# Adding squares over channel tiles on VectorE before the product with ones

**Trace summary.** One profiled execution on the slowest core, in us unless ns is written; L12 is line 12 of the kernel. 1 busy time (PEld: TensorE's weight loads), 2 busy tenths in 40 slices (PEclk: granted clock), 3 DMA queues, 4 the chain that ended last, 5 costly groups with the idle time before them and its releaser, 6 DMA issues.

```text
span 284.8 us, 9032 instructions; the slowest of 8 cores (279.4 to 284.8 us)
## 1 busy us (share of the span) xinstructions
PE 256.8 (90%) x4015; PEld 238.4 (84%) x4015; DVE 142.3 (50%) x304; ACT 89.7 (32%) x193; POOL 8.0 (3%) x33
## 2 busy tenths in 40 slices
PE   0699999999999989999979999984899999999981
PEld 0589999899999989999968889883789999999950
DVE  1693726897747479467974711203133334433332
ACT  3682522723212144122363321202230332222241
POOL 8101000000000000000000000000000000000000
PEclk9999999997999999999999999997598888888886
DMA  6997769859998622678804749989998898988911
GB/s 147 278 240 242 256 218 308 301 183 260 254 274 276 226 85 79 218 204 242 282 17 150 204 159 298 264 302 279 280 299 255 298 308 260 289 302 273 273 49 37
DMA packets 20419, 65.25 MB, mean 229 GB/s; under 512 B 3411, under 2 KB 3803, under 8 KB 20381
## 3 DMA queue, kind: packets, MB, share of 16 engines
q1 hardware_dynamic: 20381, 64.68, 73.7%
HBM read 64.41 MB, written 0.26 MB: 227 GB/s over the span
## 4 chain that ended last, share of the span: by engine, by line
PE 77%; DVE 10%; ACT 4%; issue 3%; DMA 3%; SPq 1%; DVEq 0%
PE ps L1254 32%; PE ps L1245 8%; PE ps L1246 7%; PE ps L1247 7%; PE ps L1666 7%; DMA x<-x_t_d 3%; PE ps L1235 3%; PE ps L1469 3%; DVE conv L888 2%; PE ps L1522 2%; DVE weights_lo L811 1%; PE ps L1549 1%; PE ps L1380 1%; PE ps L1519 1%; PE ps L1551 1%
## 5 line engine op out<-in xcount | busy, mean ns | idle before, releaser
L1245 PE MATMUL ps<-x_hi,weights_hi 128*128 128x264 f32 (+1 forms) x208 | 64.2, 309 | 9.8 <-DVE weights_lo L811 9.3
L1246 PE MATMUL ps<-x_lo,weights_hi 128*128 128x264 f32 (+1 forms) x208 | 61.2, 294 | 0.0
L1247 PE MATMUL ps<-x_hi,weights_lo 128*128 128x264 f32 (+1 forms) x208 | 61.1, 294 | 0.0
L1254 PEld LDWEIGHTS ps<-x_t,block 128*64 128x64 f32 x1408 | 57.0, 156 | 3.2 <-issue 2.3
L1254 PE MATMUL ps<-x_t,block 128*64 128x66 f32 x1408 | 56.6, 244 | 1.9 <-DVE x_t L1153 1.3
L1245 PEld LDWEIGHTS ps<-x_hi,weights_hi 128*128 128x128 f32 (+1 forms) x208 | 40.3, 194 | 12.7 <-issue 9.4
L1246 PEld LDWEIGHTS ps<-x_lo,weights_hi 128*128 128x128 f32 (+1 forms) x208 | 40.6, 195 | 0.1
L1247 PEld LDWEIGHTS ps<-x_hi,weights_lo 128*128 128x128 f32 (+1 forms) x208 | 40.3, 194 | 0.0
L1666 PE MATMUL ps<-block,act 128*64 128x256 f32 x176 | 30.8, 438 | 0.9 <-DVE act L1209 0.9
L1165 DVE SCALAR_TENSOR_TENSOR ffn_conv<-ps,halved_gate_taps,ffn_conv 128x64 f32<-128x64 f32 x40 | 9.5, 279 | 40.7 <-ACT ffn_conv L765 40.4
L888 DVE SCALAR_TENSOR_TENSOR conv<-xpad,halved_taps,conv 128x528 f32<-128x528 f32 x30 | 23.1, 769 | 1.1
(11 more groups left out here) (229 smaller groups left out, 352.3 us busy)
## 6 DMA issues: line engine op xcount, KB each, us to landing
block<-w_up_d SPq DMA_DIRECT2D x44, 512.0 KB, 5.5
block<-w_dn_d SPq DMA_DIRECT2D x22, 512.0 KB, 5.4
block<-w_out_d SPq DMA_DIRECT2D x16, 512.0 KB, 5.3
block<-w_xs_d SPq DMA_DIRECT2D x8, 512.0 KB, 6.0
block<-w_z_d SPq DMA_DIRECT2D x8, 512.0 KB, 5.3
x<-x_t_d SPq DMA_DIRECT2D x8, 264.0 KB, 8.6
block<-w_uq_d SPq DMA_DIRECT2D x4, 512.0 KB, 5.8
block<-w_q_d SPq DMA_DIRECT2D x4, 384.0 KB, 11.9
```

The source lines that it names most:

```text
L1245: mm(out, hi[:, w], xhi[:, k, c0:c1], start=k == 0, stop=False)
L1246: mm(out, hi[:, w], xlo[:, k, c0:c1], start=False, stop=False)
L1247: ins = mm(out, lo[:, w], xhi[:, k, c0:c1], start=False, stop=k == KD - 1)
L1254: ins = mm(ps[h * OWN:(h + 1) * OWN, bank, c:c + width], w[:, h * OWN:(h + 1) * OWN], rhs, start=start, stop=stop, skip_group_check=True)
```

**Timings so far.**

- time, median of 3 runs: 286.75 us (284.85 to 288.85)
- profiled execution, its own time: 286.58 us
- its span on the slowest core (core 6): 284.8 us (the other cores 279.4 to 283.3)
- TensorE busy: 256.8 us, 90%
- VectorE busy: 142.3 us, 50%
- ScalarE busy: 89.7 us, 32%
- DMA: 65.25 MB, 229 GB/s in the mean

**Computes.**

```python
def rms_norm(x, gain):
    xf = x.astype(jnp.float32)
    y = xf * lax.rsqrt(jnp.mean(xf * xf, axis=-1, keepdims=True) + EPS)
    return (y * gain.astype(jnp.float32)).astype(x.dtype)
...
    hn = rms_norm(h, norm_mix_pre[l])
    q_c, kv_c, k_pe, z, xbc, dt_raw = split_cols(hn @ w_in[l], IN_SPLITS)
    attn = mla_group(...)      # norms q_c (384 wide) and kv_c (256 wide)
    ssm = ssd_group(...)       # norms y (2 groups of 512) after the gate with z
    mix = jnp.concatenate([rms_norm(attn, attn_out_norm[l]), ssm], axis=-1) @ w_out[l]
    h = h + rms_norm(mix, norm_mix_post[l])
    hn = rms_norm(h, norm_ffn_pre[l])
    h = h + rms_norm(conv_ffn(hn, w_up[l], ffn_conv_w[l], ffn_conv_b[l], w_down[l]), norm_ffn_post[l])
```

**Change tried.** For four of the norms the squares of the channel tiles are first added up on VectorE, and TensorE multiplies the ones matrix by that sum once:

- kv: one add of the two tiles, in place, 528 columns. 2 products in place of 4.
- SSM: two `tensor_reduce` over 4 tiles each (264 elements read and 66 written per partition), into `red`, 132 columns. 2 products of 132 columns in place of 16 of 66.
- attention: one `tensor_reduce` over 8 tiles (528 read, 66 written), ahead of `attn_t`'s gain. 2 products in place of 16.
- h1: one `tensor_reduce` over 8 tiles, behind the gain of `h1_g`. 2 products in place of 16, and they wait for both halves of the squares.

`tensor_reduce` sums the innermost dimension of what it is given, so the tile dimension is put innermost by the access pattern: neighbours in the sum lie 66 words (264 bytes) apart. `red` lies in the memory of `q_sq`.

```diff
+        red = q_sq[:, 0:GROUPS * WIN]
...
             lower("B1")
+            dve.wait_ge(s_kvsq, KKV)
+            ve.tensor_tensor(kvsq[:, 0, :], kvsq[:, 0, :], kvsq[:, 1, :], ALU.add).then_inc(s_kvsq, 1)
...
+            def added(squares, dst):
+
+                return ve.tensor_reduce(dst, squares.rearrange("p t q -> p q t"), AX.X, ALU.add)
+
...
             probs_lower(1)
+            dve.wait_ge(s_nsq, 1)
+            for g in range(GROUPS):
+                ins = added(y_sq[:, 4 * g:4 * g + 4, :], red[:, g * WIN:(g + 1) * WIN])
+            ins.then_inc(s_red, 1)
             maxes(3)
...
             dve.wait_ge(s_nsq, 2)
+            added(att_sq[:, :, :], red[:, 0:WIN]).then_inc(s_red, 1)
...
                 step(gained(half_of(h1_g, a), half_of(h1, a), vec[:, V_FF:V_FF + KD], 4 * a))
+            dve.wait_ge(s_nsq, 6)
+            added(h1_sq[:, :, :], red[:, 0:WIN]).then_inc(s_red, 1)
             dve.wait_ge(s_rn, 4)
...
-                    pe.wait_ge(s_kvsq, KKV)
+                    pe.wait_ge(s_kvsq, KKV + 1)
                     pe.wait_ge(s_qnt, 1)
-                    for j in range(KKV):
-                        for h, (c0, c1) in enumerate(WHOLE):
-                            ins = mm(ps[:, 6 + h, 0:HALF], ones[:, :], kvsq[:, j, c0:c1], start=j == 0,
-                                     stop=j == KKV - 1)
+                    for h, (c0, c1) in enumerate(WHOLE):
+                        ins = mm(ps[:, 6 + h, 0:HALF], ones[:, :], kvsq[:, 0, c0:c1], start=True, stop=True)
...
-            pe.wait_ge(s_nsq, 1)
-            for g in range(GROUPS):
-                ins = sums(6, g * WIN, [y_sq[:, 4 * g + t, :] for t in range(4)], g == 0)
-            ins.then_inc(s_nss, 1)
+            pe.wait_ge(s_red, 1)
+            halves(6, 0, GROUPS * WIN, ones, red[:, :], True, True).then_inc(s_nss, 1)
...
-            pe.wait_ge(s_nsq, 2)
-            sums(2, 0, [att_sq[:, h, :] for h in range(HEADS)]).then_inc(s_nss, 1)
+            pe.wait_ge(s_red, 2)
+            halves(2, 0, WIN, ones, red[:, 0:WIN], True, True).then_inc(s_nss, 1)
...
-            for a in range(2):
-                pe.wait_ge(s_nsq, 5 + a)
-                ins = sums(1, 0, [h1_sq[:, 4 * a + t, :] for t in range(4)], a == 0)
-            ins.then_inc(s_nss, 1)
+            pe.wait_ge(s_red, 3)
+            halves(1, 0, WIN, ones, red[:, 0:WIN], True, True).then_inc(s_nss, 1)
```

More of the change, by code:

```diff
@@ L314, in layer @@
         s_ol, s_olc = sem("o_lat_done"), sem("o_lat_copied")
-        s_nsq, s_nss, s_rn, s_at = (
-            sem(n) for n in ("norm_squares", "norm_square_sums", "norm_factors_ready", "attn_t"))
+        s_red, s_nsq, s_nss, s_rn, s_at = (
+            sem(n) for n in ("norm_squares_added", "norm_squares", "norm_square_sums", "norm_factors_ready", "attn_t"))
         s_conv, s_tanh, s_silu = sem("conv_done"), sem("conv_tanh"), sem("silu_ready")
```

**Outcome.** New time over old: 0.9939, so faster.

The changed kernel took 284.72 us (median of 21 runs, 282.78 to 306.49), the kernel before 286.67 us in the same round (21 runs, 284.67 to 304.77). The ratio is 0.9939, with a 95% interval from 0.9916 to 0.9963: faster by 0.6%, a small difference that is clear of the scatter and well within 2%. The forecast was 284.2 us, within 2%. Some executions of either kernel run at a lower clock on one die or both and take longer: ratios and counts of cores leave these out here, medians do not. The profiled execution took 285.78 us.

A forecast was written before the change was run, and what follows sets the result against it. TensorE was taken as the bound (77% of the chain of waits, busy 90%). Terms -0.9 - 0.75 - 0.1 + 0.2 - 0.9 = -2.45 us from the profiled 286.58 gave 284.1; forecast 284.2 us, range 281.2 to 288.0.

The forecast's parts named there:

- kv, -0.9: kv squares: 4 of 8 records go, TensorE saves 0.89 us, VectorE's 0.71 us add is hidden, gain reaches the end.
- SSM, -0.75: SSM squares: TensorE saves 0.76 us; two reductions of 0.39 us each on VectorE do not make it wait.
- Attention, -0.1: Attention squares: 0.71 us reduction while TensorE stands still, then 0.34 us sums; L540 starts at 182.0 against 182.12.
- h1, +0.2, or +0.7 at full clock: h1 squares: reduction waits behind both gain products; L540 starts 0.2 us later on core 6, 0.7 on core 7.
- The stop inside the mixer's sums, -0.9: TensorE's 1.85 us instruction stop at record 20 moves away with 60 fewer records; half of it taken as gain.
- the place 44 records into the MLP: Where the forecast put the moved instruction stop: record 80 from the mixer's sums, past h1's 4.
- One bound: Lower end of the range, 281.2 us: the whole 1.85 taken off core 6, and a run 1 us below.
- wrong if reductions take over 1 us: Sign against the forecast, which priced the reductions at 0.71 us for 528 elements and 0.39 for 264.
- The slow reduction: Rival, all three reductions: strided reads cost up to 2.1 us per 528 elements, giving 288.3 us; 13%.
- The clock low for longer into the MLP: Rival: more TensorE idling prolongs the low clock, 50 records more at 55 ns cost 1.2 us: 285.3; 12%.
- It does not show: Rival: another core or another stall sets the end, and the time stays at 286 to 287 us; 10%.
- The supply as the bound from 180 us on: Rival: instruction supply bounds there, shortening only moves stalls; kv and SSM gain 1.65, h1 costs 0.2: 285.1; 17%.

The follow-up runs named there:

- experiment 3: Attention and h1 parts alone, kv and SSM as in the kernel before: 284.77 us, ratio 0.9874.
- experiment 5: The changed kernel run again, beside experiments 6 to 8 on one chip: 282.43 us, ratio 0.9891 to the kernel before.
- experiment 8: The changed kernel with two idle products of 240 columns behind the decay sums, where TensorE pauses: 282.54 us.
- experiment 12: The changed kernel run again, in one round with experiments 9 to 11: 283.83 us, ratio 0.9936 to the kernel before.
- experiment 1: The kv part alone, everything else as in the kernel before: 284.96 us, ratio 0.9862.
- experiment 2: The kv and SSM parts, attention and h1 as in the kernel before: 283.10 us, ratio 0.9809.
- experiment 9: The kernel with kv and SSM alone, its two strided reductions replaced by two additions that read along the row: 283.38 us.
- experiment 10: Experiment 9 plus idle products: 2 behind the decay sums, 4 behind the mixer's sums, 2 behind h1's: 281.66 us, ratio 0.9882.
- experiment 11: The kv and SSM parts alone again, attention and h1 as in the kernel before: 282.70 us, ratio 0.9881.
- experiment 6: The kernel before with 34 idle products (68 records) at the start of TensorE's list: 284.56 us, ratio 0.9943.
- experiment 4: The changed kernel with reductions summing neighbours along the row (wrong sums, same counts): 528 elements took 0.70 us instead of 1.10; no total time given.
- experiment 7: The kernel before with 64 idle products (128 records) at the start of TensorE's list: 289.36 us, ratio 1.0112.

**Why the forecast held, and which of its steps did not.**

**kv, -0.9.** Measured -0.89, and the add costs nothing where it was put. The term left out that TensorE's clock may fall for 3.4 us later on in the same stretch: a core with the fall pays 1.53 us, and 4 of 8 cores had it before, 7 of 8 after. By the counts over all kernels that is 1.53 x (45/64 - 13/32) = 0.5 us more, if the kv part is its cause.

**SSM, -0.75.** TensorE's saving was right (1.09 to 0.38 us). The step that failed is the price of a reduction of 264 elements: 0.61 us and not 0.39. The prediction had said that beyond 0.8 us for both anything is lost one for one. They take 1.15 together, and TensorE lost 0.15 ahead of the sums and 0.11 behind them (0.08 + 0.03), so the net is about -0.5: of the 0.35 us by which both reductions passed 0.8, 0.26 was lost, three quarters.

**Attention, -0.1.** The same step failed: 1.10 us and not 0.71, so +0.31. What the prediction did not have at all is the sequel. In the five profiles with this part and a strided reduction (the changed kernel, experiments 3, 5, 8 and 12) the output blocks behind it took 9.4 to 10.0 us by the median core; in the six without it and with the start as before (the kernel before, experiments 1, 2, 9, 10 and 11) they took 10.0 to 11.4. The means of the two groups, 9.6 and 10.7, say about 1 us back. The longer pause before the blocks may give the instruction queue time to get ahead, or the 28 records fewer may move the stops. The places alone do not explain it: with stops 174 and 48 records ahead of the mixer's sums the blocks took 11.4 us without the pause (experiment 6), 10.3 with one of 0.52 us (experiment 4) and 9.4 to 9.5 with 0.92 us (the changed kernel, experiments 5 and 12). The closest pair, experiment 4 and the changed kernel, differs in the read of the reductions alone. That speaks for the pause, but no run takes the pause away and leaves the rest.

**h1, +0.2, or +0.7 at full clock.** From the mixer's sums to the MLP's first product, less the stop, it was 7.23 us at half clock and 6.57 at full before and 7.72 after: +0.5 and +1.15. Take the 0.39 us of the reduction off and the forecast's terms are there within 0.1 us.

**The stop inside the mixer's sums, -0.9.** It was there on 6 of 8 cores before, 0.78 us on the mean of all eight, and on none after. Experiments 6 and 7 show that it is moved by the count of records alone. The change takes 60 records out ahead of the stop at record 20 of the sums, so the places are record 80 counted from the sums' first and 127 less, 47 before it: the stop of 1.96 us stands just there, and the place 44 records into the MLP, where the forecast looked, has no stop on any core. So that it moves, and by how much, was read rightly; the forecast looked for it behind the sums, and it stands ahead of them. Its size was luck: the forecast took half of core 6's 1.85 us because it could not choose between nothing and all of it, and the mean over cores happens to give nearly the same number.

**The sum.** -0.89 - 0.5 + 0.3 - 1.0 + 0.8 - 0.8 + 0.5 = -1.6 us (h1 as the middle of 0.5 and 1.15), against a measured -1.95 us in the runs of the result, -3.15 in experiment 5 and -1.61 in experiment 12. The forecast was -2.45. The MLP's +2.06 of the table is not in this sum; it belongs to the clock of 0.81, and whether the change has a part in it is open (last part). The largest term of the sum, -1.0 in the output blocks, is the one whose cause no run settles. The forecast held in part by luck, as its misses had both signs: reductions 0.39 us too cheap at two norms and 0.2 each at the third, the clock's fall left out, against a gain in the output blocks that it did not see. By its own sign, "wrong if reductions take over 1 us", its price of a reduction was wrong (1.10 us). One bound is also off by its own terms: the whole 1.85 us where 0.9 stands in the sum, and a run 1 us below, give 282.2 and not 281.2.

**The rivals.** *The slow reduction* was right in its mechanism and wrong in its reach: the price is 1.10, under the 1.5 us from which it would have turned the sign. *The clock low for longer into the MLP* did not come: the stretch at 0.5 lasted 6.8 us on 7 of 8 cores before and on all 8 after. *It does not show* did not come either, as the interval of the ratio ends at 0.9963. *The supply as the bound from 180 us on* is half right: with kv and SSM alone 2.0 to 2.2 us were left at the end on the cores above 0.95, but experiment 10 gave back two thirds of what it won ahead of the dense stream. By the Trainium skill ("Runtime: NRT & Kernel Launch", section "Instruction fetch mechanics") crossing such a boundary is mostly hidden. Up to the attention's sums at 181 us the trace of the kernel before agrees, with no such stop above 0.3 us on any core; behind them it does not, and the output blocks of the changed kernel have stops of 0.43 to 2.11 us at one and the same record, give or take one, on 7 of 8 cores.

**What to carry to other kernels.**

Price an operation on VectorE by a row with the same access pattern, not only with the same count: two additions along the row took 0.6 of the time of the two strided reductions that they replaced (0.72 us against 1.15). A sum on ones that TensorE runs beside other work is cheap, and replacing it only pays where VectorE is idle and TensorE is not waiting on that very chain (kv and SSM here, not attention and h1). Before explaining a gain late in a kernel by the edit, look whether the edit merely moved the places where TensorE runs out of instructions; a few idle products ahead of the stretch tell where they lie. What such a move is worth can't be read from the total time, as the idle products can move the start of the work as well (by 1.0 us earlier in experiment 6 and 2.9 us later in experiment 7).

**What the runs showed of the hardware.**

A strided float32 read from SBUF costs VectorE's reduction 0.70 to 0.75 ns an element at 264 bytes, on top of 0.70 us for 528 elements and 0.42 us for 264.

From 180 us on TensorE stops at places a fixed count of records apart, about 127, though not at every place on every core; 34 idle products at the start moved them.

In part of the executions the granted clock of two, four or six cores goes to 0.81 near 205 to 211 us and stays there through the MLP; in experiments 5 to 8, on another chip, it goes there for 4 to 15 us at a time. Core 0 and core 6 of the kernel before, and core 4 and core 1 of the changed one, each pair in this order, over the same 58 us:

```profile
212.00:270.00 58.00, 53.50 (x1325) 49.99 (x1320) 22.14 (x97) 16.06 (x51) 0.00 (x0) 1.00 0.91 287
...
212.00:270.00 58.00, 58.00 (x1268) 54.81 (x1265) 20.64 (x90) 14.91 (x46) 0.00 (x0) 0.81 0.89 283
```

```profile
212.00:270.00 58.00, 51.90 (x1293) 48.36 (x1289) 20.97 (x91) 14.96 (x47) 0.00 (x0) 1.00 0.90 284
```

```profile
212.00:270.00 58.00, 58.00 (x1269) 54.72 (x1267) 20.72 (x90) 14.28 (x45) 0.00 (x0) 0.81 0.90 287
```

At 1.00 TensorE is idle 4.5 us of 58 and still gets 57 records further; at 0.81 it never idles, and the stretch takes 63.09 us on almost every such core, where the other cores of the kernel before take 58.7 to 61.0. Both profiled executions had their slowest core among these (core 6 before, core 1 after), and on them the MLP is bound by TensorE alone. The forecast took core 6 for the bound without reading that. In the 17 runs of the changed kernel that the ratio of the result uses, the cores at or below 0.95 have a mean span of 281.6 us and the others 279.5. It does not explain the whole scatter of the times, as the three of these runs without such a core had a median of 285.07 us, no less than the rest. Nor is it settled whether the change makes it more frequent: such a core was there in 3 of 19 runs of the kernel before against 6 of 8 of the changed one in the last round, but in 14 of 17 against 6 of 6 in the second, and in all 11 of the kernel before in the first. I have found nothing in the kernels that sets it off.
